# The optional expert blocks of a mixture-of-experts layer: from unrolled nested tests to a loop of six with flat tests

## The edit

The further blocks become a loop of four rounds of six blocks with flat tests, `if i * 6 + 32 + j < n`, inside one test `n > 32`; the block number is a register, and the buffer parities stay constants by place in the round. Up to 56 blocks are provided for instead of 53. GpSimd copies each further block's indices to a small tile with a register offset before the indirect DMAs, the gathers lose `bounds_check`, and the wait for the gathered rows at the end of each further block moves behind the loop.

```diff
--- before.py
+++ after.py
@@ -43,8 +43,8 @@
 NSEL = 33
 SLOTS = 96
 NTHR = 10
-MAXBLK = 53
-MAXOVER = 21
+MAXBLK = 56
+MAXOVER = 24
 ROUND = 12582912.0
 
 
@@ -2466,10 +2466,12 @@
         def further(engine, each):
 
             n = engine.value_load(blocks[0:1, MAXBLK:MAXBLK + 1], min_val=NE, max_val=MAXBLK)
-            with ExitStack() as open_tests:
-                for b in range(NE, MAXBLK):
-                    open_tests.enter_context(engine.If(n > b))
-                    each(b)
+            with engine.If(n > NE):
+                with engine.Fori(0, (MAXBLK - NE) // 6) as i:
+                    for j in range(6):
+                        with engine.If(i * 6 + (NE + j) < n):
+                            each(i * 6 + (NE + j), (NE + j) % 3, j % 2, i * 2 + (NE + j) // 3 + 1, i * 3 + (NE + j) // 2 + 1)
+            return n
 
         @block.sync
         def _(sp):
@@ -2484,53 +2486,71 @@
             for b in range(3, NE):
                 load(b, b % 3, b)
 
-            def each(b):
-                load(b, b % 3, sp.value_load(blocks[0:1, b:b + 1], min_val=0, max_val=NE - 1))
+            def each(b, w, par, wu_count, count):
+                load(b, w, sp.value_load(blocks[0:1, bass.ds(b, 1)], min_val=0, max_val=NE - 1))
 
             further(sp, each)
 
         @block.gpsimd
         def _(pool):
-            def gather(b):
-                pool.indirect_dma_start(out=x[b % 2][slot, :], out_offset=None, in_=h2_rows,
-                                        in_offset=bass.IndirectOffsetOnAxis(ap=tokens[slot, b, 0:1], axis=0),
-                                        bounds_check=TT if b < 2 else TT - 1, oob_is_err=False).then_inc(x_loaded[b % 2], 16)
-
-            def scatter(b):
+            turn, fetch = pool.alloc_register("turn"), pool.alloc_register("fetch")
+
+            def gather(par, index):
+                pool.indirect_dma_start(out=x[par][slot, :], out_offset=None, in_=h2_rows,
+                                        in_offset=bass.IndirectOffsetOnAxis(ap=index, axis=0)).then_inc(x_loaded[par], 16)
+
+            def scatter(par, index):
+                for c, y in enumerate((y_p, y_s)):
+                    pool.indirect_dma_start(out=y, out_offset=bass.IndirectOffsetOnAxis(ap=index(c), axis=0), in_=out[par][slot, :], in_offset=None,
+                                            bounds_check=y.shape[0] - 1, oob_is_err=False, compute_op=ALU.add).then_inc(stored[par], 16)
+
+            def scatter_first(b):
                 pool.wait_ge(out_act, b + 1)
                 pool.wait_ge(out_dve, b + 1)
                 if b >= 1:
                     pool.wait_ge(stored[1 - b % 2], 32 * ((b - 1) // 2 + 1))
-                for c, y in enumerate((y_p, y_s)):
-                    pool.indirect_dma_start(out=y, out_offset=bass.IndirectOffsetOnAxis(ap=tokens[slot, b, c:c + 1], axis=0), in_=out[b % 2][slot, :], in_offset=None,
-                                            bounds_check=y.shape[0] - 1, oob_is_err=False, compute_op=ALU.add).then_inc(stored[b % 2], 16)
-
-            gather(0)
-            gather(1)
+                scatter(b % 2, lambda c: tokens[slot, b, c:c + 1])
+
+            gather(0, tokens[slot, 0, 0:1])
+            gather(1, tokens[slot, 1, 0:1])
             for b in range(NE):
                 pool.wait_ge(xt_done, b + 1)
-                gather(b + 2)
+                gather(b % 2, tokens[slot, b + 2, 0:1])
                 if b >= 1:
-                    scatter(b - 1)
-            scatter(NE - 1)
+                    scatter_first(b - 1)
+            scatter_first(NE - 1)
             pool.wait_ge(stored[1], 32 * (NE // 2))
-            pool.wait_ge(x_loaded[0], 16 * (NE // 2 + 1))
-            pool.wait_ge(x_loaded[1], 16 * (NE // 2 + 1))
-
-            def each(b):
-                pool.wait_ge(xt_done, b + 1)
-                gather(b + 2)
-                scatter(b)
-                pool.wait_ge(stored[b % 2], 32 * (b // 2 + 1))
-                pool.wait_ge(x_loaded[b % 2], 16 * (b // 2 + 2))
-
-            further(pool, each)
+
+            def each(b, w, par, w_count, count):
+
+                pool.reg_mov(turn, b + 1)
+                done = pool.snap(turn)
+                pool.reg_mov(fetch, b - (NE - 1))
+                copied = pool.snap(fetch)
+                pool.wait_ge(xt_done, done)
+                nc.gpsimd.tensor_copy(gidx[slot, par, :], tokens[slot, bass.ds(b + 2, 1), :].rearrange("p b c -> p (b c)")).then_inc(gidx_ready, 1)
+                nc.gpsimd.tensor_copy(sidx[slot, par, :], tokens[slot, bass.ds(b, 1), :].rearrange("p b c -> p (b c)")).then_inc(sidx_ready, 1)
+                pool.wait_ge(xt_done, NE)
+                pool.wait_ge(gidx_ready, copied)
+                gather(par, gidx[slot, par, 0:1])
+                pool.wait_ge(out_act, NE)
+                pool.wait_ge(sidx_ready, copied)
+                pool.wait_ge(out_act, done)
+                pool.wait_ge(out_dve, done)
+                scatter(par, lambda c: sidx[slot, par, c:c + 1])
+                pool.wait_ge(stored[par], count * 32)
+                pool.sem_inc(scattered, 1)
+
+            n = further(pool, each)
+
+            pool.wait_ge(x_loaded[0], (n + 1) // 2 * 16 + 16)
+            pool.wait_ge(x_loaded[1], n // 2 * 16 + 16)
 
         @block.tensor
         def _(pe):
             def transpose_rows(b, par, count):
                 pe.wait_ge(x_loaded[par], 16 * count)
-                if b >= 1:
+                if not (isinstance(b, int) and b < 1):
                     pe.wait_ge(xT_act, b)
                     pe.wait_ge(xT_dve, b)
                 for k in range(KD):
@@ -2583,11 +2603,11 @@
                 transpose_rows(b + 2, b % 2, b // 2 + 2)
             down(NE - 1, (NE - 1) % 3, (NE - 1) // 3 + 1)
 
-            def each(b):
-                gate_and_up(b, b % 3, b % 2, b // 3 + 1)
+            def each(b, w, par, w_count, count):
+                gate_and_up(b, w, par, w_count)
                 transposes(b)
-                transpose_rows(b + 2, b % 2, b // 2 + 2)
-                down(b, b % 3, b // 3 + 1)
+                transpose_rows(b + 2, par, count + 1)
+                down(b, w, w_count)
 
             further(pe, each)
 
@@ -2603,7 +2623,7 @@
 
             def copy_out(b, par, count):
                 act.wait_ge(down_done, b + 1)
-                if b >= 2:
+                if not (isinstance(b, int) and b < 2):
                     act.wait_ge(stored[par], 32 * count - 32)
                 nc.scalar.copy(out[par][slot, 0:512], PS[5][slot, :])
                 nc.scalar.copy(out[par][row[0], 768:D], PS[5][row[3], 0:256])
@@ -2618,10 +2638,10 @@
                 copy_rows(b + 2, b % 2)
             copy_out(NE - 1, 1, NE // 2)
 
-            def each(b):
+            def each(b, w, par, w_count, count):
                 silu(b)
-                copy_rows(b + 2, b % 2)
-                copy_out(b, b % 2, b // 2 + 1)
+                copy_rows(b + 2, par)
+                copy_out(b, par, count)
 
             further(act, each)
 
@@ -2658,11 +2678,11 @@
                 copy_rows(b + 2, b % 2)
             copy_out(NE - 1, 1, NE // 2)
 
-            def each(b):
-                weighted(b, slot_weight[:, b, :].unsqueeze(2))
+            def each(b, w, par, w_count, count):
+                weighted(b, slot_weight[:, bass.ds(b, 1), :].rearrange("p b j -> p j b"))
                 copies(b)
-                copy_rows(b + 2, b % 2)
-                copy_out(b, b % 2, b // 2 + 1)
+                copy_rows(b + 2, par)
+                copy_out(b, par, count)
 
             further(dve, each)
 
```

## The program it belongs to

```python
def hier_moe(h, ...):               # h: 1032 tokens x 1024 (1024 prompt, 8 sample)
    ...
    weights = (p_top * jax.nn.softmax(top_v, axis=-1)).astype(h.dtype)
    expert = grp[:, None] * EXPERTS_PER_GROUP + top_i
    ...
    def expert_block(args):
        xb, e = args
        return (jax.nn.silu(xb @ w_gate[e]) * (xb @ w_up[e])) @ w_down[e]
    ...
    return jnp.zeros((M, D), h.dtype).at[s_tok].add(out[dest] * s_w[:, None])
```

## Where the time went without the edit

| what | value |
|---|---|
| time, median of 3 | 2549.52 us (2548.94 to 2556.28) |
| the profiled execution's own time | 2548.94 us |
| its span in the profile | 2547.2 us, 46955 instructions |
| PE (matmul) busy | 2273.9 us (89%) |
| PEld (weight load) busy | 1631.8 us (64%) |
| DVE / ACT / POOL busy | 764.2 / 509.2 / 442.9 us |
| bytes moved | 336.54 MB, mean 132 GB/s |

### One profiled run, no edit

How to read it: one execution, slowest core, us unless ns; L and a number is a source line. 1 busy time by engine, 2 the same in 40 slices (tenths; PEclk the granted TensorE clock), 3 DMA queues, 4 the chain that set the end, 5 groups by cost and what they waited for, 6 DMA issues and landing times. The chain is left out here.

```text
span 2547.2 us, 46955 instructions
## 1 busy us (share of the span) xinstructions
PE 2273.9 (89%) x20007; PEld 1631.8 (64%) x20007; DVE 764.2 (30%) x1601; ACT 509.2 (20%) x1413; POOL 442.9 (17%) x511
## 2 busy tenths in 40 slices
PE   8999998997879999789769999999569989898986
PEld 6456655886756666467546666644268877787775
DVE  2017342553557666344420000011321111111111
ACT  2211111332125555333200000001101111111110
POOL 1044120221310111210210000011011211211112
PEclk9999999998559999889879999999779999999998
DMA  5000300001300000375470100032479999999993
GB/s 175 33 33 34 141 3 1 2 2 39 68 1 1 2 1 2 83 186 159 119 218 17 33 34 33 0 102 83 155 280 352 348 339 354 352 341 346 342 366 105
DMA packets 188652, 336.54 MB, mean 132 GB/s; under 512 B 33807, under 2 KB 81432, under 8 KB 188238
## 3 DMA queue, kind: packets, MB, share of 16 engines
q1 hardware_dynamic: 166646, 305.97, 35.4%
q0 software_dynamic: 13632, 21.44, 3.6%
q10 hardware_dynamic: 8160, 6.07, 0.8%
HBM read 316.70 MB, written 44.55 MB: 142 GB/s over the span
## 5 line engine op out<-in xcount | busy, mean ns | idle before, releaser
L2547 PE MATMUL psum<-f_W,f_xT 128*32 128x384 f32 x3264 | 377.0, 507 | 48.9 <-DMA f_W<-w_up 47.1
L2549 PE MATMUL psum<-f_W,f_xT 128*32 128x128 f32 x3264 | 381.6, 281 | 0.0
L2549 PEld LDWEIGHTS psum<-f_W,f_xT 128*32 128x32 f32 x3264 | 366.2, 114 | 4.4
L2083 PE MATMUL psum<-hT,x_wg 128*128 128x344 f32 x768 | 228.0, 455 | 4.1 <-DMA x_wg<-w_in 4.1
L400 PE MATMUL psum<-w,hT 128*128 128x512 f32 (+1 forms) x512 | 201.2, 550 | 0.0
L2083 PEld LDWEIGHTS psum<-hT,x_wg 128*128 128x128 f32 x768 | 146.9, 191 | 81.0 <-DMA x_wg<-w_in 4.2
L2547 PEld LDWEIGHTS psum<-f_W,f_xT 128*32 128x32 f32 x3264 | 147.6, 113 | 53.9 <-issue 42.9
L400 PE MATMUL psum<-hT,w 128*128 128x344 f32 x576 | 169.1, 454 | 0.0
L400 PEld LDWEIGHTS psum<-w,hT 128*128 128x128 f32 x512 | 96.7, 192 | 96.3 <-issue 89.3
L1620 ACT ACTIVATE a_P<-psum,a_nmax 128x512 f32<-128x512 f32 (+4 forms) x256 | 123.1, 494 | 125.8 <-DVE a_nmax L1538 85.6
L2636 DVE TENSOR_TENSOR f_a<-f_sg,psum 128x384 f32<-128x384 f32 x34 | 18.9, 554 | 421.8 <-ACT f_sg L2602 421.8
(11 more groups left out here) (521 smaller groups left out, 3646.8 us busy)
## 6 DMA issues: line engine op xcount, KB each, us to landing
f_W<-w_gate SPq DMA_DIRECT2D x34, 2048.0 KB, 20.7
f_W<-w_up SPq DMA_DIRECT2D x34, 2048.0 KB, 26.2
f_W<-w_down SPq DMA_DIRECT2D x34, 2048.0 KB, 22.6
k_stage<-cache_nsa SPq DMA_DIRECT2D x128, 192.0 KB, 2.5
w<-w_in SPq DMA_DIRECT2D x6, 2048.0 KB, 8.1
x_wg<-w_in SPq DMA_DIRECT2D x8, 1024.0 KB, 11.3
x<-x_prompt SPq DMA_DIRECT2D x8, 512.0 KB, 5.6
o_w<-w_out SPq DMA_DIRECT2D x2, 2048.0 KB
```

The costliest lines, as they stand in the source:

```text
L2083: ins = nc.tensor.matmul(PS[b + i][:, 0:n], wg[q % 3][:, k, i, c:c + P], hT[:, k, t0:t0 + n], start=(k == 0), stop=(k == KD - 1))
L2547: nc.tensor.matmul(PS[bank][row[t], 0:NQ], xT[par][:, k, row[t]], m[:, k, 0:NQ], start=(k == 0), stop=(k == KD - 1))
L2549: ins = nc.tensor.matmul(PS[bank][row[3], P * t:P * t + P], xT[par][:, k, row[t]], m[:, k, NQ:FE], start=(k == 0 and t == 0), stop=(k == K ...
```

## A guess before measuring

It took the weight stream (about 345 GB/s) to bound the blocks from 1874 us, and a latency chain the last 57 us. Gathers 9, tail 7 and failing tests 37 sum to 53 us, rounded to 50: 2599 us, range 2564 to 2640.

## Timing with the edit

Slower: a run takes 3.8% more time than it did.

The changed kernel takes 2648.1 us (median of 4 runs, 2645.39 to 2649.17) against 2549.23 us: a ratio of 1.0385 with a 95% interval of 1.0357 to 1.0414, about 99 us slower. The direction was forecast; the size was not, and the time lies above the range.

A forecast was written before the change was run, and what follows sets the result against it.

The forecast's parts named there:

- The direction: Whole kernel: the change makes it slower, chance 0.93, against 0.05 for the same time and 0.02 for faster.
- the price of a failing test: After TensorE's last matmul: 22 failing tests, each a jump priced as the small gather's 2.3 us, 50 us, +37 us net.
- The mechanism: TensorE's failing tests at the end: jumping over some 256 matmuls and as many weight loads needs an instruction fetch nearly every time.
- the hidden 13 us: End of the kernel: jumps begin at TensorE's last matmul, 2534.1 us; the span ended at 2547.2, hiding 13 of 50 us.
- The term that held: the gathers: Weight stream: without bounds check about 1,130 empty slots of gathers 2 to 33 fetch 4 KB rows, 4.6 MB: 9 us, at most 13.
- The tail of the further blocks: Last 57 us: gather of 96 rows behind two index copies, +4 us; with the second block and register arithmetic +7 us.

## Looking back

### Why the prediction was wrong in its size

**The main cause.** The changed kernel is about 99 us slower (2648.1 against 2549.2 us) because TensorE, after its last matmul, still has 22 failing flat tests in four rounds ahead of it (each an `if` of its own, none inside another), and nearly every jump makes it load instructions anew. From the last matmul to the end of the span pass 122.5 us, against 13.3 us before; 49 pieces of instructions of 16 KB arrive in them, and from the last scatter's issue at 2520.4 us on no engine does other work that the trace names. With TensorE's further blocks unrolled and nested again, and all other engines left in the loop, the kernel takes 2544.9 us, 20.5 us pass behind the last matmul, and the 48 additional pieces are gone. With the loop kept and only the tests nested inside each round, it takes 2544.5 us. A test by itself shows no such price: where it passes, TensorE has no gap in the changed kernel (block 33's first matmul starts at 2496.93 us, while block 32's last one, from 2496.74 us, still runs).

**The step that failed: the price of a failing test.** The prediction took 22 jumps at 2.3 us, the landing time of a small gather, 50 us in all, of which 13 us would be hidden: +37 us. The mechanism, a load of instructions at nearly every jump of this kernel, and the hidden 13 us were right. The term was mis-sized: 122.5 us over 22 failing tests and 3 jumps back to the start of the loop are 4.9 us each, with two pieces each (49 in 25 jumps). So +109 us stood where +37 us were forecast. The three jumps back were left out, and one landing of a small DMA was too low a price for a jump that brings in two pieces. A body of 275 matmuls and as many weight loads does not fit into one piece: the kernel before loads 160 pieces for TensorE's 40,014 matmuls and weight loads, 250 to a piece as an estimate. Why a pair takes 4.9 us, the runs do not show. The Trainium skill, "Runtime: NRT & Kernel Launch", section Instruction fetch mechanics, says that a taken branch to a target outside the current window of two pages (pieces of 16 KiB) has to wait for the fetch of the target's page; the 49 pieces in the empty 122.5 us agree.

**The price is not one per jump.** With nested tests in the loop TensorE makes 7 jumps in place of 25, and two pieces arrive in the 16.1 us after its last matmul; at 4.9 us each the jumps alone would have taken 34 us, and they took at most 2.3 us each. On GpSimd, whose bodies are short, 25 jumps cost at most about 7 us. The reading that fits is that a jump is dear where the walk goes round through more code than stays in the engine. That the start and the end of the loop stayed resident with nested tests is inferred from the missing loads; the size at which it stops was not varied. The same section of the Trainium skill gives TensorE 128 KiB of instructions, with 256 to a piece of 16 KiB; by that, estimated, a body of 550 is 2.1 pieces and a round of six 206 KB, too much to stay. Both runs are in line with it. The section's window of two pages is not borne out by the nested tests: their jumps pass over nearly whole rounds, some 13 pieces by the 250 above, and load no more than the kernel before does at its end.

**The term that held: the gathers.** The prediction put 9 us (13 at most) on the rows of empty slots that are now fetched. Taking only the bounds check out of the kernel before cost 10.5 us (ratio 1.0055, 1.0038 to 1.0071), with 26.72 MB on the queue of the gathers and scatters instead of 21.44. In the profiled runs 8.8 us of it lie between the first and the last issue of the weight loads and 2.0 us behind. With the buffers at the changed kernel's addresses that stretch takes 648.8 us without the fetched rows, and 649.0, 654.2 and 654.8 us in the three kernels with them, so there the term may be smaller.

**The tail of the further blocks** was forecast at +7 us: 4 for the gather of 96 rows that TensorE waits for, the rest for the second block and register arithmetic. From the last load's issue to the last matmul it is 52.8 us against 49.7, +3 us; TensorE's longest wait for a gather there grew from 6.5 to 9.8 us. 2 of the 3 us already come from the bounds check alone.

**What the prediction did not see: 32 bytes.** Raising the bound from 53 to 56 blocks lengthens the table of constants and moves every buffer behind it, the weight buffers from address 75744 to 75776. Padding of 32 bytes alone makes the kernel before 23.5 us faster (2531.5 against 2555.0 us). 32 bytes more in the changed kernel, which put the weight buffers at 32 modulo 64 as before, make it 22.2 us slower (2670.3 us; 16.4 us if the 5.8 us by which the kernel before differed between the two series are taken off). In the profiled runs 10.5 us of it lie in the stretch of the weight loads in the kernel before (659.3 to 648.8 us) and 20.5 us in the changed kernel (649.0 to 669.5 us); ahead of the experts it is 5 and 9 us. The Trainium skill, "DMA: Bandwidth & Descriptors", section How a descriptor splits into AXI transactions, says that a descriptor that does not start at a multiple of 256 bytes has its first transaction start at the boundary below, and that the bytes ahead of its start are fetched unused and cost time on the bus all the same. The weight buffers went from 224 to 0 modulo 256 and 1.4% more bytes of weights arrived in 500 us (2.9% in the changed kernel), which agrees in its direction only: the addresses that moved are those written to, and 256 was not told from 64.

**The sum.** +109 us (tests), +10 us (gathers, 2 of them in the tail), +1 us (the rest of the tail) and -16 to -24 us (addresses) make +96 to +104 us; measured are +99 us. The terms come from single profiled executions and from medians of several series, so the sum is no closer than that. Without the accident of the addresses, which made the miss look smaller, the change would have cost about 115 us (2670.3 against 2555.0 us).

### What to carry to other kernels

Count what each engine still has to pass when the work is done: a loop with flat tests makes all the remaining tests fail one by one, here at the highest price on the engine with the longest bodies, while nested tests leave the round with one. Price such a jump by the code it lands in (here two pieces of 16 KB, 4.9 us), and look whether the walk comes round through more code than stays resident. And see what a changed constant does to the addresses of buffers behind it: a shift of 32 bytes here was worth some 20 us in either direction.

### What the runs showed of the hardware that was not expected

- A failing test over a TensorE body of 550 instructions cost 4.9 us and loaded two pieces of 16 KB when six such bodies were walked round; jumping between the start and the end of the same loop loaded 2 pieces in the 16.1 us at its end, as many as the kernel without a loop.
- The same weight loads moved 161.34 MB instead of 159.08 MB from 100 to 600 us behind the first issue of w_down when the buffers behind the constants were moved by 32 bytes, from 224 to 0 modulo 256; in the changed kernel 162.01 MB against 157.46 MB with a further 32 bytes, at 32 modulo 256.
